# A gated linear attention's state recurrence on VectorE: eleven steps in a row, or one scan over a spread layout

## The edit

The recurrence of a round becomes one `tensor_tensor_scan` over 128 x 12 elements, in which the 12 steps of one value channel lie next to each other and the decay of step 0 is zero, so that each channel starts anew. The stored states get the same layout, `p q v s` in place of `p q s v`, so TensorE reads them as weights with a stride of 12 elements (48 bytes). For the scan, VectorE brings the decays into step order (`steps`), sets the first to zero, and spreads them over the 128 value channels (`spread`, in the room of V that is not yet in use). ScalarE copies the gains of a round from PSUM into `dS` in the new layout, with four instructions. The next gain matmuls now wait for ScalarE's copies (`gain_out`), no longer for the recurrence (`states`). ScalarE's copies wait for the recurrence before, which reads `dS`, and the value copies into the upper half of V wait for the last recurrence.

```diff
--- before.py
+++ after.py
@@ -2434,29 +2434,29 @@
     pair_of = lambda i: (ORDER[i] // 2, ORDER[i] % 2)
     segs = [(0, S), (S, TT)]
     own = E.aT[:].rearrange("p k t -> p (k t)")
-    St = own.rearrange("p (q s v) -> p q s v", q=4, v=P)
+    St = own.rearrange("p (q v s) -> p q v s", q=4, v=P)
     sq, rstd = lambda n: E.aT[:, n, :], lambda n: E.aT[:, 5 + n, :]
     wide = lambda b: E.ps[:, b * BANK:b * BANK + TT]
     with ExitStack() as c:
         sb = lambda n, s: c.enter_context(nc.sbuf_tensor(n, s, FP))
-        dec = sb("gla_dec", [P, 4, NCH])
+        dec, steps = sb("gla_dec", [P, 4, NCH]), sb("gla_steps", [P, 4, NCH])
         lgB, qd, ki = sb("gla_lgB", [P, 2, 2, TT]), sb("gla_qd", [P, 4, TT]), sb("gla_ki", [P, 4, TT])
-        uq = sb("mla_uq", [P, 3, HEADS * QK])
+        dS, uq = sb("gla_dS", [P, P, NCH]), sb("mla_uq", [P, 3, HEADS * QK])
         lg, B = (lambda i: lgB[:, 0, i % 2, :]), (lambda i: lgB[:, 1, i % 2, :])
         chunks = lambda t: t.rearrange("p (c t) -> p c t", t=C)
 
         early = V[:].rearrange("p t n -> p (t n)")
-        reset = early[:, 0:TT]
+        reset, spread = early[:, 0:TT], early[:, 3 * 512:6 * 512]
         AT = lgB[:].rearrange("p a b t -> p (a b t)")[:, 0:16 * P].rearrange("p (u h i z t) -> p u h i z t", u=2, h=2, i=2, z=2)
 
         oT = gg
         keys = gg[:].rearrange("p q t -> p (q t)").rearrange("p (i n) -> p i n", n=512)
-        (reset_in, w_in, stored, squared, summed, rooted, scaled, logit, biased, negated, exped, logged, sigmoid, cum, ends, expo, key_exp, dec_exp,
-         in_exp, key_mul, in_mul, key_turned, key_act, key_dve, half_gains, gains, state_steps, states, unit, unit_act, unit_dve,
+        (reset_in, spreads, w_in, stored, squared, summed, rooted, scaled, logit, biased, negated, exped, logged, sigmoid, cum, ends, expo, key_exp, dec_exp,
+         in_exp, key_mul, in_mul, key_turned, key_act, key_dve, half_gains, gains, gain_out, firsts, states, unit, unit_act, unit_dve,
          scored, masked, out, taken, rest) = (sem(f"gla_{n}") for n in (
-             "reset_in", "w_in", "gates_stored", "squared", "summed", "rooted", "scaled", "logit", "biased", "negated", "exped", "logged", "sigmoid", "cum", "ends",
+             "reset_in", "spreads", "w_in", "gates_stored", "squared", "summed", "rooted", "scaled", "logit", "biased", "negated", "exped", "logged", "sigmoid", "cum", "ends",
              "expo", "key_exp", "dec_exp", "in_exp", "key_mul", "in_mul", "key_turned", "key_act", "key_dve", "half_gains", "gains",
-             "state_steps", "states", "unit", "unit_act", "unit_dve", "scored", "masked", "out", "taken", "rest"))
+             "gain_out", "first_steps", "states", "unit", "unit_act", "unit_dve", "scored", "masked", "out", "taken", "rest"))
 
         fill = [(h, a, b) for h in range(HEADS) for a, b in segs] + [(None, t * P, t * P + P) for t in range(6)]
         NQ = 2 * HEADS
@@ -2469,7 +2469,6 @@
         dves_upto = lambda f: sum(by_dve(x) for x in range(f + 1))
         bank_s = lambda u, h2: (3 if u % 2 == 0 else 0) + h2
         bank_o = lambda u, h2: 5 + h2 if u % 2 == 0 else (7, 2)[h2]
-        chunk_of = lambda z, step: (step + 8 if step < 4 else step - 4) if z == 0 else 11 - step
         place = lambda z, t: (t if z == 0 else 3 - t) if t < 4 else (t - 4 if z == 0 else 5 - t)
         with nc.Block() as block:
             @block.sync
@@ -2536,7 +2535,7 @@
                         pe.wait_ge(biased, 2)
                         pe.wait_ge(rooted, 4)
                     else:
-                        pe.wait_ge(states, i)
+                        pe.wait_ge(gain_out, i)
 
                     def part(r, t, at):
                         for h2 in range(2):
@@ -2579,7 +2578,7 @@
                     if u >= 2:
                         pe.wait_ge(taken, 2 * (u - 1))
                     else:
-                        pe.wait_ge(states, 4)
+                        pe.wait_ge(gain_out, 4)
                     for i in range(2):
                         for h2 in range(2):
                             h = 2 * j + h2
@@ -2591,7 +2590,7 @@
                         ch = 4 * g + cc
                         for h2 in range(2):
                             lo = 64 * h2
-                            last = pe.matmul(o(h2)[:, 64 * cc:64 * cc + 64], St[lo:lo + 64, 2 * z + j, step_of(z, ch) - 1, :],
+                            last = pe.matmul(o(h2)[:, 64 * cc:64 * cc + 64], St[lo:lo + 64, 2 * z + j, :, step_of(z, ch) - 1],
                                              qd[lo:lo + 64, 2 * z + j, ch * 64:(ch + 1) * 64],
                                              start=False, stop=((z, cc) == left[-1]), skip_group_check=True)
                     last.then_inc(out, 1)
@@ -2635,6 +2634,8 @@
                         if h is not None:
                             ins = act.activation(qh[0:QK, h, a:b], E.bank(f % 3, b - a, QK), ACT.Copy, scale=QK ** -0.5)
                         else:
+                            if a >= 3 * P:
+                                act.wait_ge(states, 4)
                             ins = act.activation(V[:, a // P, :], E.bank(f % 3), ACT.Copy)
                         ins.then_inc(unit_act, 1)
                 for m in range(5):
@@ -2667,6 +2668,14 @@
                     act.activation(ki[:, q, :], B(i), ACT.Exp, scale=-1 / 16).then_inc(in_exp, 1)
                     act.activation(qd[:, q, :], B(i), ACT.Exp, scale=1 / 16).then_inc(in_exp, 1)
                     copy_units(after_turn(i))
+                    act.wait_ge(gains, i + 1)
+                    if i >= 1:
+                        act.wait_ge(states, i)
+                    for r in range(2):
+                        for count, at, first in ((4, (5 + r) * BANK, 4 + r if z == 0 else 5 - r), (2, 7 * BANK + 256 * r, r if z == 0 else 1 - r)):
+                            last = act.activation(dS[:, :, first:first + 2 * count - 1:2].rearrange("p v s -> p s v"),
+                                                  E.ps[:, at:at + count * P].rearrange("p (s v) -> p s v", v=P), ACT.Copy)
+                    last.then_inc(gain_out, 1)
                     if i < 2:
                         bias(i + 2)
                         softplus(i + 2)
@@ -2713,27 +2722,18 @@
                     for f in fs:
                         if by_dve(f):
                             dve.wait_ge(unit, f + 1)
+                            if fill[f][1] >= 3 * P:
+                                dve.wait_ge(states, 4)
                             dve.tensor_copy(V[:, fill[f][1] // P, :], E.bank(f % 3)).then_inc(unit_dve, 1)
 
-                def gained(i, step):
-
-                    z, odd, p = pair_of(i)[0], step % 2, (step % 4 if step < 4 else step - 4) // 2
-                    r = odd if z == 0 else 1 - odd
-                    at = (7 * BANK + 256 * r if step < 4 else (5 + r) * BANK) + P * p
-                    return E.ps[:, at:at + P]
-
                 def state(i):
-
-                    q, z = ORDER[i], pair_of(i)[0]
-                    dve.wait_ge(gains, i + 1)
-                    dve.wait_ge(dec_exp, i + 1)
-                    dve.tensor_copy(St[:, q, 0, :], gained(i, 0)).then_inc(state_steps, 1)
-                    for step in range(1, NCH - 1):
-                        dve.wait_ge(state_steps, (NCH - 2) * i + step)
-                        ch = chunk_of(z, step)
-                        ins = dve.scalar_tensor_tensor(out=St[:, q, step, :], in0=St[:, q, step - 1, :], scalar=dec[:, q, ch:ch + 1],
-                                                       in1=gained(i, step), op0=ALU.mult, op1=ALU.add)
-                        ins.then_inc(state_steps, 1) if step < NCH - 2 else ins.then_inc(states, 1)
+                    q = ORDER[i]
+                    dve.wait_ge(firsts, i + 1)
+                    dve.tensor_copy(spread.rearrange("p (v s) -> p v s", s=NCH), steps[:, q, :].unsqueeze(1).to_broadcast([P, P, NCH])).then_inc(spreads, 1)
+                    dve.wait_ge(spreads, i + 1)
+                    dve.wait_ge(gain_out, i + 1)
+                    dve.tensor_tensor_scan(St[:, q].rearrange("p v s -> p (v s)"), spread,
+                                           dS[:].rearrange("p v s -> p (v s)"), 0.0, ALU.mult, ALU.add).then_inc(states, 1)
                 dve.wait_ge(reset_in, 16)
                 negate(0)
                 negate(1)
@@ -2744,6 +2744,14 @@
                     q, (z, j) = ORDER[i], pair_of(i)
                     dve.wait_ge(key_exp, i + 1)
                     dve.tensor_tensor(lg(i), lg(i), gk[:, j, :], ALU.mult).then_inc(key_mul, 1)
+                    dve.wait_ge(dec_exp, i + 1)
+
+                    if z == 0:
+                        dve.tensor_copy(steps[:, q, 4:12], dec[:, q, 0:8])
+                        dve.tensor_copy(steps[:, q, 1:4], dec[:, q, 9:12])
+                    else:
+                        dve.tensor_copy(steps[:, q, 1:12], dec[:, q, 10::-1])
+                    dve.memset(steps[:, q, 0:1], 0.0).then_inc(firsts, 1)
```

## What the kernel has to compute

```python
q_dec = q * exp(b)                    # b: cumulative log gate inside a chunk
k_inv = k * exp(-b)
k_end = k * exp(b[..., -1:, :] - b)
g_end = exp(b[..., -1, :])            # one factor per chunk and key channel
a = where(incl, q_dec @ k_inv.T, 0)
o_intra = a @ v
def step(s, xs):                      # over the chunks, in order
    qd_c, ke_c, v_c, ge_c = xs
    o = einsum('bhcd,bhdv->bhcv', qd_c, s)
    s = s * ge_c[..., None] + einsum('bhcd,bhcv->bhdv', ke_c, v_c)
    return s, o
```

## Where the time went without the edit

| what | value |
|---|---|
| time, median of 3 runs | 2962.13 us (2957.96 to 2963.96) |
| profiled execution: its own time | 2963.96 us |
| profiled execution: span | 2962.2 us |
| TensorE matmuls busy | 2753.6 us, 93% of the span |
| VectorE busy | 1148.9 us, 39% |
| ScalarE busy | 930.3 us, 31% |
| GpSimd busy | 403.4 us, 14% |

### One profiled run, no edit

The page is one execution under the profiler, slowest core; times in us unless marked ns, Lnnn a source line. Parts: engine busy times, 40 slices in busy tenths (PEclk is TensorE's granted clock), DMA queues, the critical chain, the costliest instruction groups (busy, mean ns, idle before and its releaser), DMA issues. The chain is left out here.

```text
span 2962.2 us, 50286 instructions
## 1 busy us (share of the span) xinstructions
PE 2753.6 (93%) x21610; PEld 2053.4 (69%) x21610; DVE 1148.9 (39%) x1652; ACT 930.3 (31%) x1526; POOL 403.4 (14%) x332
## 2 busy tenths in 40 slices
PE   8988889999998998999999999998997788799999
PEld 6764654444444884556788888886786677688887
DVE  3225342223224416455442323233443455444333
ACT  4235331111112224345331212223373445432222
POOL 0014120000000402153100000010003555200001
PEclk9999899999999999999999999999997999899999
DMA  6537719999995111000111212111210000223331
GB/s 246 199 139 267 285 57 380 403 401 406 398 403 195 43 50 57 24 29 29 57 58 57 71 57 68 59 57 61 86 36 30 4 4 7 104 80 98 99 99 57
DMA packets 153632, 389.56 MB, mean 132 GB/s; under 512 B 9471, under 2 KB 100506, under 8 KB 140666
## 3 DMA queue, kind: packets, MB, share of 16 engines
q1 hardware_dynamic: 141226, 198.40, 19.7%
q10 hardware_dynamic: 12240, 188.75, 15.7%
HBM read 381.36 MB, written 5.77 MB: 131 GB/s over the span
## 5 line engine op out<-in xcount | busy, mean ns | idle before, releaser
L2143 PE MATMUL ps<-mlp_h_low,mlp_w_high 128*128 128x512 f32 (+1 forms) x768 | 272.0, 354 | 0.0
L2143 PE MATMUL ps<-mlp_h_high,mlp_w_high 128*128 128x512 f32 (+1 forms) x768 | 271.9, 354 | 0.0
L2143 PE MATMUL ps<-mlp_h_high,mlp_w_low 128*128 128x512 f32 (+1 forms) x768 | 271.6, 354 | 0.0
L1997 ACT ACTIVATE mlp_w_high<-mlp_ring 128x2048 fp32r<-128x2048 f32 x64 | 122.2, 1912 | 316.1 <-PE ps L2143 316.1
L2143 PE MATMUL ps<-mlp_x_low,mlp_w_high 128*128 128x512 f32 (+1 forms) x576 | 204.0, 354 | 0.0
L2143 PE MATMUL ps<-mlp_x_high,mlp_w_high 128*128 128x512 f32 (+1 forms) x576 | 203.9, 354 | 0.0
L2143 PE MATMUL ps<-mlp_x_high,mlp_w_low 128*128 128x512 f32 (+1 forms) x576 | 203.7, 354 | 0.0
L254 POOL TENSOR_TENSOR aT<-aT 128x512 f32<-128x512 f32 (+1 forms) x30 | 59.6, 1986 | 1030.3 <-ACT aT L246 1029.7
L2001 DVE TENSOR_TENSOR mlp_w_low<-mlp_ring,mlp_w_high 128x2048 fp32r<-128x2048 f32 x64 | 146.6, 2293 | 62.8 <-ACT mlp_w_high L1997 62.8
L2207 DVE SCALAR_TENSOR_TENSOR hT<-ps,mod,hT 128x512 f32<-128x512 f32 x96 | 63.5, 662 | 255.9 <-PE ps L2143 255.9
L2143 PEld LDWEIGHTS ps<-mlp_h_high,mlp_w_high 128*128 128x128 f32 x768 | 145.2, 189 | 20.4
(11 more groups left out here) (556 smaller groups left out, 5933.0 us busy)
## 6 DMA issues: line engine op xcount, KB each, us to landing
mlp_ring<-in_mlp_w_dram SPq DMA_DIRECT2D x64, 1024.0 KB, 5.3
e_wg<-in_w_gate_dram ACTq DMA_DIRECT2D x15, 4096.0 KB, 15.3
e_wu<-in_w_up_dram ACTq DMA_DIRECT2D x15, 4096.0 KB, 14.6
ring<-in_w_down_dram ACTq DMA_DIRECT2D x15, 4096.0 KB, 14.8
ring<-in_ada_w_dram SPq DMA_DIRECT2D x16, 2048.0 KB, 8.9
h_rest<-in_ada_w_dram SPq DMA_DIRECT2D x8, 2048.0 KB, 8.4
ring<-in_w_in_dram SPq DMA_DIRECT2D x6, 2048.0 KB, 11.1
proj_ring<-in_even_w_in_dram SPq DMA_DIRECT2D x8, 1024.0 KB, 5.1
```

Of the source, the lines that this page charges most:

```text
L1997: act.activation(self.high[:, slot], self.ring[:, slot], ACT.Copy).then_inc(self.w_high, 1)
L2143: last = pe.matmul(bank(st, n, s, b - a), w[:, st % 2, k, n * P:(n + 1) * P], x[:, k, a:b], start=(k == 0 and p == 0), stop=(k == KT - 1 a ...
```

## Timing with the edit

New time over old: 1.0088, so slower.

The changed kernel took 2991.27 us (median of 5, 2977.62 to 2994.41) beside 2963.96 us for the kernel before (5 runs). Over all the runs on record (26 of the changed kernel, with a median of 2988.23 us) the ratio is 1.0088, 95% interval 1.0067 to 1.0107, so about 26 us slower.

A forecast was written before the change was run, and what follows sets the result against it. VectorE's own sequence, recurrence included, was taken to bound rounds 0 to 2 of the stage. Recurrences 0.3 to 1.2 us longer in three rounds, the rest absorbed, summed to +1 to +3.6 us: 2965 us, range 2960 to 2975.

The forecast's parts named there:

- The recurrence gets 0.3 to 1.2 us longer in three rounds, 1 to 3.6 us in all: VectorE's recurrence in rounds 0 to 2: from 4.02 us to 4.3 to 5.2 us, with spread copy and scan.
- the predicted sum: Whole kernel: +1 to +3.6 us, from the longer recurrences in three rounds, with the other added work absorbed.
- Two terms on the way: VectorE's spread copy of 1,536 elements: at most 2.0 us out of PSUM, estimated 0.9 to 1.7 us out of SBUF.
- ScalarE's four copies take about 2 us and have room: ScalarE in each round: four gain copies, about 2 us, fit behind the gain matmuls because its softplus waits for VectorE.
- The small copies, the memset and the fourth recurrence are absorbed: VectorE: small copies and memset fit 0.97 us of idle time; 1.54 us before the last value copy absorb the fourth recurrence.
- The stride costs TensorE little: TensorE's state-weight bursts, 32 loads in 1.86 us, 0.058 us apiece: the 48-byte stride was expected to cost little.
- If loads take twice as long, 10 us and 2975 us in all, at 0.3: Strongest rival, chance 0.3: the kernel's 176 state-weight loads each take twice as long, adding some 10 us, 2975 us in all.

## Review

### Why the prediction was wrong

The prediction forecast 2965 us (2960 to 2975) and a chance of 0.62 of no change over 0.2%; the kernel took 2991.27 us beside 2963.96, and over all runs it was 1.0088 times the kernel before, about 26 us slower.

**The main cause is the stride of the state's weights.** The new layout, made for the scan, puts neighbouring value channels 12 elements (48 bytes) apart, and TensorE reads each weight column so. A burst of 32 such loads and matmuls takes 4.56 us instead of 2.00, and between the bursts the granted clock is at 1.2 in place of 2.4 GHz for most of the time, so the neighbours with unchanged operands slow down as well. The six output units, in which TensorE uses the states behind the four rounds, grew from 28.99 to 53.86 us. With the changed kernel's scan and copies kept, and only these reads put back to neighbouring elements (the wrong ones, so the result is not the reference's), the kernel took 2968.37 us and the output units 29.0 us at full clock. With the old recurrence and only the strided layout, it took 2997.05 us, some 3 us of it for VectorE's steps, which got slower too, and the output units took 53.9 us.

**Where the prediction put the cost, step by step.**

- *The recurrence gets 0.3 to 1.2 us longer in three rounds, 1 to 3.6 us in all.* Right in kind and just under its lower edge in size: the spread copy took 0.95 us and the scan 3.36, 4.26 us from the copy to the next key product against 4.02, so 0.24 us a round and 0.7 in three. With the reads put back the whole kernel was 1.0021 of the one before, 1.5 to 10.7 us by its interval, which holds the predicted sum but doesn't confirm it. Two terms on the way were loose: three copies of 0.689 us are 2.07 us and not at most 2.0, and for a copy out of SBUF no row was shown.
- *ScalarE's four copies take about 2 us and have room.* No row stood behind the 2 us, and they were too small: the copies took 2.91 us, since a copy of 512 elements written at a stride of 48 bytes took 1103 ns against 598 ns for one written without. They nearly had room: one round shows 0.62 us of VectorE waiting for the bias behind them.
- *The small copies, the memset and the fourth recurrence are absorbed.* They were. VectorE still waited 0.81 to 1.27 us for the turned keys behind the small copies in the second to fourth round, and 1.12 us ahead of the last value copy. With the reads put back, the time from one key product to the next was 14.24 and 14.16 us in the second and third round against 14.00 and 13.94, which is the longer recurrence and nothing more.
- *The stride costs TensorE little.* This is the step that failed, and it was a guess: the bursts were known to be bound by their loads, at 0.058 us a load, and nothing in the trace priced a strided one. The six bursts took 25.13 us in place of 11.11, 14.0 us more.
- *If loads take twice as long, 10 us and 2975 us in all, at 0.3.* The rival had the right mechanism with a size too small: a burst took 2.3 times as long, and its clock term was missing. The output units grew by 24.87 us, of which the 14.0 are the bursts and the other 10.9 us are scores and masked products at the lower clock.

The traced execution was 32.4 us longer than the traced one of the kernel before (a span of 2994.6 against 2962.2 us): 4.6 us stood at the start of the output units, 24.9 came in them, 5.5 in the stage of the keys and gates behind, and 2.5 were gained in the rest. Of the first 4.6 us nothing is owed to the rounds: VectorE's first instruction of this stage already began 5.05 us later (1130.79 against 1125.74).

The 5.5 us behind the output units are not shown to come from the stride. That stage took 47.51 us at a granted clock of 0.89 in the kernel before and 52.95 at 0.79 in the changed one, but also 51.13 at 0.83 with the reads put back, and 56.59 at 0.73 with a stride of 8 bytes, both times behind output units at full clock.

The Trainium skill (SBUF — State Buffer, Door 1: The DMA port swizzle, the note on cachelines) describes SBUF lines of 16 bytes, of which an access pattern has to hit each at least twice to run at full rate. The runs agree for weight loads: two fp32 elements a line, at a stride of 8 bytes, took 2.10 us a burst, and one element a line, at 48 bytes, 4.56 us. The same note of the Trainium skill calls a stride of 4 fp32 elements free; here that stride of 16 bytes took 4.00 us in place of 2.00, and the measurement decides. Nor do lines alone give the price: strides of 16 and of 48 bytes both leave one element to a line, and a burst took 4.00 and 4.56 us.

What stays open: how the clock comes to fall was not taken apart further than that slow reads bring it down and bursts of fast ones, nearly as long, do not. Nor is it settled where the 6 us left after the reads were put back belong. VectorE's rows give the longer recurrences 0.7 us of them; the rest may be stretches at the lower clock elsewhere, as in the keys and gates, and was not traced to a cause.

### What to carry to other kernels

A layout is priced at each of its readers. Before you change one for the sake of its producer, look for groups of matmuls whose time is set by their weight loads, and keep the elements of a weight column next to each other, or, with fp32 as here, at most 8 bytes apart. Where TensorE's reads slow down, price the stage at its lower clock too: in the output units that was 10.9 us beside the 14.0 us of the loads themselves, and it fell on work that nobody had touched.

### What the runs showed of the hardware that was not expected

- A strided burst takes the same at either clock. The four of 32 loads and matmuls took 4.56 us each. Of the two of 24, one took 3.42 us at a mean granted clock of 0.97 and the other 3.47 us at 0.50. So a burst is bound by the reads, 0.14 us apiece (4.56 / 32), and not by the array:

```profile
1229.90:1233.15 3.25, 3.25 (x25) 3.25 (x26) 0.00 (x0) 0.00 (x0) 0.00 (x0) 0.97 0.00 0
1255.73:1259.20 3.47, 3.46 (x25) 3.28 (x24) 0.00 (x0) 0.00 (x0) 0.00 (x0) 0.50 0.00 0
```

- TensorE's clock fell to a mean of 0.70 although its rows show it busy for 53.45 of 53.90 us. With twice as many matmuls on weights without a stride, busy for 38.66 of 39.10 us, it stayed at 2.4 GHz.
- Strides cost the other engines as well, and less: ScalarE's copy of 128x512 took 1103 ns written at 48 bytes against 598 ns, and VectorE's step of 128x128 took 443 ns against 348 when it read and wrote the state at 48 bytes. At 16 bytes that step took 449 ns, at 8 bytes 348 again: the same edge as for the weights. ScalarE's rows, with and without the stride:

```profile
L2676 ACT ACTIVATE gla_dS<-ps 128x512 f32<-128x512 f32 x8 | 8.8, 1103 | 3.5 <-PE ps L2542 3.5
...
L2667 ACT ACTIVATE gg<-ps 128x512 f32<-128x512 f32 x4 | 2.4, 598 | 8.6 <-PE ps L2526 8.4
```

- A scan over 1,536 elements took 3356 ns and one over 768 took 1758. The difference gives 2.08 ns an element and leaves 160 ns for the rest, so its time is nearly all in its elements.
